# Input requested in halves, high parts ahead of the norm's sums, one half panel for the narrow projection: the start of a two-layer decoder

### What does this kernel compute?

```python
def rmsnorm(x, g):
    xf = x.astype(F32)
    y = xf * lax.rsqrt(jnp.mean(xf * xf, axis=-1, keepdims=True) + NORM_EPS)
    return (y * g.astype(F32)).astype(x.dtype)
...
    u = rmsnorm(h, mix_norm) @ w_in
    q, k, v, qi, ki, wi, xg, xr = _split(u, (A_HEADS * HEAD_DIM, A_KV_HEADS * HEAD_DIM, A_KV_HEADS * HEAD_DIM,
                                             IDX_HEADS * IDX_DIM, IDX_DIM, IDX_HEADS, LRU_WIDTH, LRU_WIDTH))
...
    log_a = -LRU_C * gate_r * jax.nn.softplus(-lam.astype(F32))
```

### What was edited?

- x is requested in two halves of 512 columns, and the DVE, which needs half of the columns at a time, starts on the first. Ahead of them in time stands only the gain on ACT's queue; the constants follow the gain there. The small tables move to SP's queue behind panel 1, and p behind panel 2, after a wait until x has landed.
- On ACT, the transposed groups' high parts and the first four weight splits come before the norm's sums of squares.
- The 68 columns of ki_wi come as one half panel (each partition holds two rows of 4 x 68 values) instead of two panels of 4 x 68, and have one split of 272 x 2 columns instead of four of 136.
- On PE, p is transposed after ki_wi, not before it.
- On DVE, 1/rms (`factor(0)`), `taps` and `barred` come behind the first small tables; the 12 small operations on `c8` move behind the rotary embedding, ahead of the low parts of xr's last half. On ACT, the `Ln` that they need moves behind chunk kv_qi.

```diff
+NARROW = U_XG - U_KI
...
-    for name, a, b in (("ki_wi", U_KI, U_XG), ("kv_qi", U_K, U_KI), ("xr", U_XR, U_END), ("q", U_Q, U_K), ("xg", U_XG, U_XR)):
+    chunks["ki_wi"] = Chunk("ki_wi", 0, 0, HK, NARROW, "act")
+    panels.append(("ki_wi", 0, HK, 0, DM // P // HK * NARROW))
+    for name, a, b in (("kv_qi", U_K, U_KI), ("xr", U_XR, U_END), ("q", U_Q, U_K), ("xg", U_XG, U_XR)):
...
-            sp.dma_start(h[:, :, :], x.rearrange("(t p) d -> p t d", p=P)).then_inc(x_in, 16)
+            for half in range(2):
+                cols = slice(half * WC, (half + 1) * WC)
+                sp.dma_start(h[:, :, cols], x.rearrange("(t p) d -> p t d", p=P)[:, :, cols]).then_inc((x_in, x1_in)[half], 16)
             for i in range(starts["experts"]):
+                if i == 2:
+                    sp.dma_start(sml[:, :], small).then_inc(small_in, 16)
+                if i == 3:
+                    sp.wait_ge(x1_in, 16)
+                    sp.dma_start(pin[:, :, :], p.rearrange("l (t p) d -> p (l t) d", p=P)).then_inc(p_in, 16)
                 load(i, panels[i])
...
+            a.dma_start(gain[:, :], w["e_mix_norm"].partition_broadcast(P)).then_inc(gain0_in, 16)
             a.dma_start(cst[:, :], const).then_inc(const_in, 16)
-            a.dma_start(gain[:, :], w["e_mix_norm"].partition_broadcast(P)).then_inc(gain0_in, 16)
-            a.dma_start(pin[:, :, :], p.rearrange("l (t p) d -> p (l t) d", p=P)).then_inc(p_in, 16)
-            a.dma_start(sml[:, :], small).then_inc(small_in, 16)
+            turn_hi(0, 0)
             splits(1)
+            turn_hi(0, 1)
+            splits(SPL)
             a.wait_ge(const_in, 16)
             norm(0, scratch=u[:, 0, 0:DM])
-            turn_hi(0, 0)
-            turn_hi(0, 1)
-            splits(SPL)
...
-            a.wait_ge(setup, 4)
-            a.activation(c8[:, 3, :], c8[:, 2, :], ACT.Ln).then_inc(setup, 1)
...
             project("kv_qi")
+            a.wait_ge(setup, 5)
+            a.activation(c8[:, 3, :], c8[:, 2, :], ACT.Ln).then_inc(setup, 1)
             project("xr")
...
             v.wait_ge(x_in, 16)
             scaled(0, 0)
+            v.wait_ge(x1_in, 16)
             scaled(0, 1)
-            factor(0)
             turn_lo(0, 0)
+            splits(1)
             turn_lo(0, 1)
             splits(SPL)
...
             v.tensor_tensor(c8[:, 0, :], c8[:, 4, :], par("lam"), ALU.max).then_inc(setup, 1)
+            factor(0)
...
+            splits(ends[chunks["ki_wi"].last] + SPL)
...
             step(v.tensor_scalar(wi2[:, :, :], u[:, :, U_WI:U_XG], IDXH ** -0.5, None, ALU.mult))
+            v.wait_ge(setup, 6)
+            step(v.tensor_scalar(c8[:, 5, :], c8[:, 2, :], -1.0, 1e-30, ALU.add, ALU.max))
...
             splits(ends[chunks["xr"].last] + LAG)
...
-            pe.wait_ge(p_in, 16)
-            for i in range(2):
-                turn(GROUP["ple"] + i, [pin[:, i * NT + t, k * P:(k + 1) * P] for t in range(NT) for k in range(PLE // P)])
...
-            chunk("ki_wi", between={1: lambda: parts_ready(0, 1)})
+            def narrow_chunk():
+
+                c = chunks["ki_wi"]
+                pe.wait_ge(lo_done, 1)
+                for k in range(DM // P):
+                    if k == KS:
+                        parts_ready(0, 1)
+                    row, at = divmod(k, DM // P // HK)
+                    cols = slice(at * NARROW, (at + 1) * NARROW)
+                    for t in range(NT):
+                        ins = three(ps[:, c.banks + t, 0:NARROW], left_xT(k, t), (whi[:, 0, row, cols], wlo[:, 0, row, cols]),
+                                    k == 0, k == DM // P - 1)
+                ins.then_inc(half_used, 1)
+
+            narrow_chunk()
+            pe.wait_ge(p_in, 32)
+            for i in range(2):
+                turn(GROUP["ple"] + i, [pin[:, i * NT + t, k * P:(k + 1) * P] for t in range(NT) for k in range(PLE // P)])
             chunk("kv_qi")
```

More of the change, by code:

```diff
@@ L439, in sem @@
             return ctx.enter_context(nc.semaphore(name))
-        const_in, small_in, x_in, p_in = sem("const_in"), sem("small_in"), sem("x_in"), sem("p_in")
+        const_in, small_in, x_in, p_in = sem("const_in"), sem("small_in"), sem("x_in"), sem("x1_then_p_in")
+        x1_in = p_in
         gain0_in, gain_in = sem("gain0_in"), sem("gain_in")
@@ L706, in norm @@
                           5: (gate_ple, 3)}
+                if n == 0:
+                    a.wait_ge(x1_in, 16)
                 a.wait_ge(*summed[n])
@@ L729, in turn_hi, with project @@
                     group_hi(GROUP[NORMS[n]] + 2 * half + t, left_of[n][0][:, 4 * half:4 * half + 4, tok(t)])
+            a.dma_start(gain[:, :], w["e_mix_norm"].partition_broadcast(P)).then_inc(gain0_in, 16)
             a.dma_start(cst[:, :], const).then_inc(const_in, 16)
-            a.dma_start(gain[:, :], w["e_mix_norm"].partition_broadcast(P)).then_inc(gain0_in, 16)
-            a.dma_start(pin[:, :, :], p.rearrange("l (t p) d -> p (l t) d", p=P)).then_inc(p_in, 16)
-            a.dma_start(sml[:, :], small).then_inc(small_in, 16)
+            turn_hi(0, 0)
             splits(1)
+            turn_hi(0, 1)
+            splits(SPL)
             a.wait_ge(const_in, 16)
             norm(0, scratch=u[:, 0, 0:DM])
-            turn_hi(0, 0)
-            turn_hi(0, 1)
-            splits(SPL)
+            def project(name):
+                b = {"kv_qi": U_K, "ki_wi": U_KI, "q": U_Q, "xr": U_XR, "xg": U_XG}[name]
+                normed(u[:, :, b:b + chunks[name].width], taken(name), ACT.Copy, 0).then_inc(chunk_act, 1)
+                splits(ends[chunks[name].last] + SPL)
+            project("ki_wi")
             for i in range(2):
@@ L748, in _ @@
             a.activation(rt[:, :, 0:NE], par("router", a=DM // P), ACT.Copy).then_inc(rt_done, 1)
-            a.wait_ge(setup, 2)
+            a.wait_ge(setup, 3)
             a.activation(c8[:, 1, :], c8[:, 0, :], ACT.Exp, scale=-1.0).then_inc(setup, 1)
-            a.wait_ge(setup, 4)
-            a.activation(c8[:, 3, :], c8[:, 2, :], ACT.Ln).then_inc(setup, 1)
[L755 to L758, removed]
             def turned(ready, n, bank, dst, done, scale=1.0):
@@ L772, in indexed @@
                 a.activation(relu[:, :, 0:keys], src, ACT.Relu, scale=HD ** -0.5).then_inc(ix_relu, 1)
-            project("ki_wi")
             project("kv_qi")
+            a.wait_ge(setup, 5)
+            a.activation(c8[:, 3, :], c8[:, 2, :], ACT.Ln).then_inc(setup, 1)
             project("xr")
@@ L801, in _ @@
             a.wait_ge(gate_sb, 2)
-            a.wait_ge(setup, 7)
+            a.wait_ge(setup, 8)
             for k in range(LRU_K):
@@ L1303, in _ @@
             v.tensor_tensor(c8[:, 0, :], c8[:, 4, :], par("lam"), ALU.max).then_inc(setup, 1)
+            factor(0)
+            for k in range(CONV_DVE, LRU_K):
+                for j in range(4):
+                    v.tensor_scalar(taps[:, k - CONV_DVE, j, :], ident, par("lru_w", a=LRU_K)[:, k, j:j + 1], None, ALU.mult)
+            v.tensor_scalar(barred[:, 0, :], ident, NEG, None, ALU.mult)
+            v.tensor_copy(barred[:, 1, :], cmask).then_inc(setup, 1)
+            splits(ends[chunks["ki_wi"].last] + SPL)
             for i in range(2):
@@ L1310, in _ @@
             v.tensor_tensor(rt[:, :, NE:2 * NE], par("router", a=DM // P), rt[:, :, 0:NE], ALU.subtract).then_inc(rt_done, 1)
-            v.wait_ge(setup, 3)
+            v.wait_ge(setup, 4)
             v.tensor_scalar(c8[:, 2, :], c8[:, 1, :], 1.0, None, ALU.add).then_inc(setup, 1)
[L1314 to L1331, removed]
             splits(ends[chunks["kv_qi"].last] + LAG)
@@ L1360, in _ @@
             step(v.tensor_scalar(wi2[:, :, :], u[:, :, U_WI:U_XG], IDXH ** -0.5, None, ALU.mult))
+            v.wait_ge(setup, 6)
+            step(v.tensor_scalar(c8[:, 5, :], c8[:, 2, :], -1.0, 1e-30, ALU.add, ALU.max))
+            step(v.tensor_scalar(c8[:, 6, :], c8[:, 2, :], 1.0, None, ALU.is_equal))
+            step(v.reciprocal(c8[:, 5, :], c8[:, 5, :]))
+            step(v.tensor_tensor(c8[:, 3, :], c8[:, 3, :], c8[:, 1, :], ALU.mult))
+            step(v.tensor_tensor(c8[:, 3, :], c8[:, 3, :], c8[:, 5, :], ALU.mult))
+            step(v.tensor_tensor(c8[:, 6, :], c8[:, 6, :], c8[:, 1, :], ALU.mult))
+            step(v.tensor_tensor(c8[:, 3, :], c8[:, 3, :], c8[:, 6, :], ALU.add))
+            step(v.tensor_scalar(c8[:, 4, :], c8[:, 4, :], 0.0, None, ALU.max))
+            step(v.tensor_tensor(c8[:, 3, :], c8[:, 3, :], c8[:, 4, :], ALU.add))
+            v.memset(warm[:, 4:5], 0.0).then_inc(setup, 1)
+            step(v.tensor_scalar(c8[:, 6, :], c8[:, 3, :], -8.0, None, ALU.mult))
+            v.tensor_scalar(c8[:, 7, :], c8[:, 3, :], 8.0, None, ALU.mult).then_inc(setup, 1)
             splits(ends[chunks["xr"].last] + LAG)
@@ L2050, in turn_q @@
                 pe.wait_ge(lt_sb, 2)
-                pe.wait_ge(setup, 8)
+                pe.wait_ge(setup, 3)
                 for k in range(CONV_DVE, LRU_K):
@@ L2634, with rows @@
```

(4 more changed lines are left out.)

### What does the profiler show before the change?

One profiled execution on the slowest core, in us unless ns is written; L12 is line 12 of the kernel. 1 busy time (PEld: TensorE's weight loads), 2 busy tenths in 40 slices (PEclk: granted clock), 3 DMA queues, 4 the chain that ended last, 5 costly groups with the idle time before them and its releaser, 6 DMA issues.

```text
span 1585.4 us, 18326 instructions
## 1 busy us (share of the span) xinstructions
PE 1490.4 (94%) x6972; PEld 1088.7 (69%) x6972; DVE 923.2 (58%) x1146; ACT 791.1 (50%) x962; POOL 39.2 (2%) x51
## 2 busy tenths in 40 slices
PE   6978999999999998979999899998999999999966
PEld 5867778887788887868863588734788446886325
DVE  5665544454669876579950299710998206994015
ACT  4574434443657654467830377601777105783014
POOL 0000000000000251000000000000000000000000
PEclk7998999999999998889999999999999999999998
DMA  7322645554454521099989999999999999999981
GB/s 292 133 93 94 212 159 186 186 181 144 141 189 159 199 80 53 14 370 420 420 341 420 420 420 420 419 414 421 420 419 421 411 420 420 420 420 412 420 347 40
DMA packets 66655, 458.59 MB, mean 289 GB/s; under 512 B 9216, under 2 KB 9728, under 8 KB 11904
## 3 DMA queue, kind: packets, MB, share of 16 engines
q1 hardware_dynamic: 64592, 451.33, 71.3%
q0 software_dynamic: 1008, 4.19, 0.7%
q10 hardware_dynamic: 960, 1.82, 0.3%
HBM read 456.26 MB, written 1.05 MB: 288 GB/s over the span
## 4 chain that ended last, share of the span: by engine, by line
PE 79%; DMA 10%; DVE 5%; ACT 4%; issue 2%; SPq 0%; DVEq 0%; ACTq 0%
PE ps L1969 20%; PE ps L1971 20%; PE ps L1970 20%; PE ps L2508 8%; DMA raw<-in_experts_dram 8%; PE ps L2532 3%; DMA in_aT_lo<-in_experts_dram 2%; PE ps L2194 1%; PE ps L1951 1%; DVE wlo L1249 1%; PE ps L2438 1%; ACT whi L684 1%; DMA raw<-in_panels_dram 1%; PE ps L2363 0%; DVE cv L1587 0%
## 5 line engine op out<-in xcount | busy, mean ns | idle before, releaser
L1249 DVE TENSOR_TENSOR wlo<-raw,whi 128x1024 fp32r<-128x1024 f32 (+2 forms) x192 | 225.8, 1195 | 180.1 <-ACT whi L684 179.2
L684 ACT ACTIVATE whi<-raw 128x1024 fp32r<-128x1024 f32 (+2 forms) x192 | 194.4, 1026 | 210.4 <-PE ps L1971 195.9
L1822 DVE TENSOR_TENSOR wlo<-raw,whi 128x1024 fp32r<-128x1024 f32 x192 | 228.7, 1221 | 55.5 <-ACT whi L1082 50.1
L1082 ACT ACTIVATE whi<-raw 128x1024 fp32r<-128x1024 f32 x192 | 200.3, 1058 | 59.4 <-PE ps L1971 36.5
L1969 PE MATMUL ps<-whi,xe_hi 128*128 128x512 f32 x448 | 177.5, 396 | 9.7 <-DVE wlo L1822 7.4
L1971 PE MATMUL ps<-whi,xe_lo 128*128 128x512 f32 x448 | 176.3, 394 | 0.0
L1970 PE MATMUL ps<-wlo,xe_hi 128*128 128x512 f32 x448 | 176.0, 393 | 0.0
L1969 PE MATMUL ps<-whi,xT_hi 128*128 128x512 f32 (+2 forms) x352 | 142.5, 405 | 11.2 <-DVE xT_lo L1457 4.9
L1970 PE MATMUL ps<-wlo,xT_hi 128*128 128x512 f32 (+2 forms) x352 | 139.8, 397 | 0.0
L1971 PE MATMUL ps<-whi,xT_lo 128*128 128x512 f32 (+2 forms) x352 | 139.7, 397 | 0.0
L1876 DVE TENSOR_TENSOR act_e<-sg_e,ps 128x512 f32<-128x512 f32 (+1 forms) x16 | 9.9, 621 | 222.4 <-PE ps L2508 222.4
(11 more groups left out here) (416 smaller groups left out, 2668.2 us busy)
## 6 DMA issues: line engine op xcount, KB each, us to landing
raw<-in_experts_dram SPq DMA_DIRECT2D x168, 1024.0 KB, 16.9
raw<-in_panels_dram SPq DMA_DIRECT2D x90, 1024.0 KB, 4.9
in_end<-in_experts_dram SPq DMA_DIRECT2D x28, 1024.0 KB, 17.6
in_xT_lo<-in_experts_dram SPq DMA_DIRECT2D x28, 1024.0 KB, 18.0
in_act<-in_experts_dram SPq DMA_DIRECT2D x28, 1024.0 KB, 17.8
hn<-in_experts_dram SPq DMA_DIRECT2D x28, 1024.0 KB, 17.0
in_pT<-in_experts_dram SPq DMA_DIRECT2D x28, 1024.0 KB, 17.0
in_aT_lo<-in_experts_dram SPq DMA_DIRECT2D x28, 1024.0 KB, 17.3
```

Of the source, the lines that this page charges most:

```text
L684: a.activation(whi[:, q % SPL, 0:n, 0:width], raw[:, ring(starts, i) % RAW, k:k + n, 0:width], ACT.Copy).then_inc(hi_done, 1)
L1082: a.activation(whi[:, q % SPL, :, :], panel[:, k:k + HK, :], ACT.Copy).then_inc(s.hi_done, 1)
L1249: v.tensor_tensor(wlo[:, q % SPL, 0:n, 0:width], raw[:, ring(starts, i) % RAW, k:k + n, 0:width], whi[:, q % SPL, 0:n, 0:width], ALU.subtr ...
L1822: v.tensor_tensor(wlo[:, q % SPL, :, :], panel[:, k:k + HK, :], whi[:, q % SPL, :, :], ALU.subtract).then_inc(s.lo_done, 1)
```

### How fast was the old version?

| what | value |
|---|---|
| time, 3 runs | 1583.79 us (1581.98 to 1584.73) |
| the profiled execution / its span | 1587.34 us / 1585.4 us |
| PE, DVE, ACT busy, share of the span | 94%, 58%, 50% |
| input x (1024 KB), requested first on SP's queue at 0.75 us: issue to landing | 6.8 us |
| constants with the identity (340.5 KB), first on ACT's queue at 0.75 us | 4.5 us |
| p (512 KB) and small tables (412 KB), third and fourth on ACT's queue | 9.0 and 9.8 us |
| first multiplication by the gain; first transpose | starts at 8.57 us; 9.41 us |
| transposes of x on PE | 9.41 to 12.8 us, 16 |
| transposes of p on PE | 16.75 to 18.69 us, 8 |
| chunk ki_wi on PE, 48 matmuls of 68 columns | 18.34 to 28.78 us |
| chunk kv_qi on PE | starts at 30.39 us |
| PE granted clock, 10 to 13; 18 to 36; 36 to 40; 40 to 70 us | 1.00; 0.50; 0.96; 1.00 |

### What was expected?

PE was taken to bound the first 60 us: 2.0 + 3.6 + 1.6 = 7.2 us earlier, less about 1.2 us given back, net 6.0 us; predicted 1577.8 us, range 1573.5 to 1581.5 us.

### Faster or slower?

About level: a run takes 0.43% less time than it did.

| | before | changed | ratio, 95% interval |
|---|---|---|---|
| median | 1583.79 us (7 runs, 1581.7 to 1587.32) | 1576.85 us (7 runs, 1574.63 to 1579.97) | 0.9957, 0.9941 to 0.9973 |
| second time, on another occasion | 1583.52 us (13 runs) | 1578.95 us (8 runs) | 0.9964, 0.995 to 0.9978 |

So the change makes the kernel faster by 0.4%, 5.7 to 6.8 us by the two ratios; the medians of the second time lie 4.6 us apart.

A forecast was written before the change was run, and what follows sets the result against it.

The forecast's parts named there:

- The wait of 3.9 us for the transposed input's low parts: PE's idle spell behind the norm's sums on ACT: 3.9 us before, predicted to leave some 0.3 us.
- The wait of 1.6 us for kv_qi's first low part: PE's idle spell behind the tables on DVE: all 1.6 us predicted to go, the low part being made during ki_wi.
- the term of 3.6 us: Part of kv_qi's earlier start on PE: 3.6 us from removing the wait for the transposed input's low parts.
- The requests give 2.0 us of an earlier start: Input loading: 1 MB instead of about 1.9 MB lands before the multiplication, so transposes begin near 7.4 us, 2.0 us earlier.
- p's transposes only change places: PE around ki_wi: moving the transposes of p was predicted only to change their place, with no time term.
- kv_qi starts 7.2 us earlier, near 23 us: Start of chunk kv_qi on PE: predicted 2.0 + 3.6 + 1.6 = 7.2 us earlier, near 23 us.
- The c8 operations give back 1.2 us: Ahead of xr's last low part: 2.2 us of moved DVE operations were predicted to make PE wait about 1.2 us.
- All that follows moves along whole: Kernel after the first 60 us: everything hangs on the PE chain and was expected to move with the net 6.0 us.
- The clock: rises as long after the first wide matmuls as before, or at a fixed time, or stays high from the start: PE's clock, left open: gain stays; or 7.2 us is worth 3.6, leaving 2.4; or ki_wi shrinks by some us more.
- The feared fixed time of 36 us: PE's clock at 0.50 until 36 us regardless: the 7.2 us would be worth 3.6 us, leaving 2.4 us.
- the third case: PE's unbroken work keeps the clock high from the start, and ki_wi shrinks by some us more.
- The strongest way to the other side: Clock rises later than 36 us and late c8 work costs more: gain eaten, about 1585 us; no separate chance given.

### Why was the prediction right?

The predicted time was 1577.8 us in a range of 1573.5 to 1581.5 us; measured 1576.85 us, and 1578.95 us on a second occasion. The main cause is the order of work on ScalarE and VectorE together: ScalarE makes the transposed input's high parts ahead of the norm's sums, and VectorE takes 1/rms and the c8 operations out from ahead of the second chunk's (kv_qi's) low parts. With those two orders alone the kernel before took 1577.35 us instead of 1583.52 us, ratio 0.9956, as much as the whole change (0.9957). The total had luck in it too: in the first profile of the changed kernel the lead was 5.30 us at 55 us, and 7.6 us only after half-rate stretches of another length between 619 and 675 us, in code that the change doesn't touch.

- *The wait of 3.9 us for the transposed input's low parts goes but for 0.3 us.* Right: 0.43 us stayed in the first profile. With ScalarE's old order put back in the changed kernel the wait was 5.19 us and the time 1585.1 us, ratio 1.0001 to before.
- *The wait of 1.6 us for kv_qi's first low part goes too.* Right, and its weight was understated. It was counted as 1.6 us, but it was the second of two chains of nearly equal length. With ScalarE's order alone in the kernel before, it grew to 8.5 us and swallowed the whole gain: ratio 1.0003. VectorE's 1/rms waited there 3.36 us for the norm's sums, ahead of its set-up work, so that kv_qi's low parts came no earlier than before. So the term of 3.6 us can't be had without VectorE's order; what VectorE's order is worth without ScalarE's was not run.
- *The requests give 2.0 us of an earlier start.* This term was mis-sized: 0.65 us at the first transpose and 0.5 us at the last. The transposes were to begin near 7.4 us; they began at 8.76 us, when the constants had landed, which took 7.5 us from issue instead of 4.5 us. The estimate let 1 MB land at the old rate; in fact the changed kernel moved 0.97 MB from 1.5 to 6 us where the one before moved 1.32 MB, x's first half landed near 7.2 us instead of 6 us, and its second near 9.6 us. With all requests put back the kernel took 1577.91 us, ratio 0.9951, no loss that can be measured.
- *p's transposes only change places.* Right: with them ahead of ki_wi and the two orders, nothing was lost.
- *kv_qi starts 7.2 us earlier, near 23 us.* It started at 24.72 us in one profile and 22.82 us in another, 5.67 and 7.57 us earlier. In the first the sum is 1.5 us too large, about what the requests were overrated by. In the second it came near by luck, by two misses that cancel: the requests again, and ki_wi counted as equally long, though 21 of its 48 matmuls ran at full rate, which is worth about 2.1 us (21 times the 0.213 - 0.111 us between starts; an estimate).
- *The c8 operations give back 1.2 us.* Right: PE waited 1.06 us and the lead fell by 1.37 us. With them put back to their early place that wait was gone and the kernel took 1576.06 us.
- *All that follows moves along whole.* Only roughly: the lead of the first profile was 5.30 us at 55 us, 4.66 us near 619 us and 7.60 us near 905 us, and it changes where the half-rate stretches of the two clock records differ.
- *The clock: rises as long after the first wide matmuls as before, or at a fixed time, or stays high from the start.* None of the three as put. In the profile of the kernel before it rose at 36.3 us, 5.9 us after kv_qi began; in the two profiles of the changed one at 28.5 and 25.7 us, 3.8 and 2.9 us after. The feared fixed time of 36 us was not seen in them. Read as "0.50 until 36 us", the record was read short: before, the clock was up from 12.4 to 15.8 us too, right after x's transposes, and PE idled through most of it. In the second profile of the changed kernel PE worked on ki_wi in such a stretch (21 matmuls), in the first all 48 ran at half rate. So the third case came true in part, in some executions. This may be why taking ScalarE's order away costs 7 us by the ratios (1.0001 - 0.9957 = 0.0044 of 1583.8 us) where the trace shows a start only 4.84 us later; the share of the clock in a median is argued from the profiles and not shown, since no run could hold it fixed.

The strongest way to the other side, a later rise and dearer c8 work, didn't occur in any profile of the changed kernel.

### What carries over to other kernels?

When a wait on the busiest engine is removed, ask which other chain ends just behind it: here ScalarE's order was worth 0 us without VectorE's, and taking it out of the whole change cost all 7 us. A trace shows one wait at a time; a run of a part alone shows what stands behind it. When work is moved later on one engine (here the norm's sums), look for what waits for it on another (here 1/rms, which held up VectorE for 3.36 us until it was moved too). Splitting and reordering requests is worth what the landing times say, not what the bytes say: two halves landed later than half the bytes at the old rate would have. Put statistics that are needed only at a chunk's end behind the operands that its first matmul needs.

### What did the runs show of the hardware?

- The granted clock fell while PE was busy. With 68-column matmuls issued without a pause from 13.1 us it fell at 15.4 us; with wide matmuls ahead of the transposes, at 15.6 us. In every profile it next rose only after kv_qi's matmuls of 512 columns had begun (at 28.5 and 25.7 us against 24.72 and 22.82 us in the changed kernel, at 36.3 us against 30.39 us in the one before). The Trainium skill, TensorE: Matmul & The Clock Gate, section "What's actually happening", says that the number of slow matmuls at a start varies from run to run of the same kernel. The runs agree: of kv_qi's first matmuls, 8 were followed at half rate in one profile of the changed kernel and 6 in another.
- A profile's clock column can't be read ahead of the record's first entry: it said 1.00 where the starts of 512-column matmuls lay 0.43 us apart. The same page of the Trainium skill, section "Seeing it yourself", warns that the clock's trace events have been seen to be unreliable, and asks for a cross-check; here the starts serve as one.
- The 68-column matmuls, each with a load of 128 x 128 weights, started every 0.111 us at full rate and every 0.213 us at half rate. The same page of the Trainium skill, section "LDWEIGHTS (loading the stationary operand)", gives a load of 128 columns as 128 / 1.2 ns, 107 ns. The full-rate pace lies near that figure and the half-rate pace near twice it; the loads' own rows are longer, 0.19 us at full rate and 0.33 us at half rate, and overlap. That the load sets the pace was not tested.
